# Forming the state-space branch's gated output (g + 1) * y on GpSimd instead of VectorE

**Trace summary.** The page is one execution under the profiler, slowest core; times in us unless marked ns, Lnnn a source line. Parts: engine busy times, 40 slices in busy tenths (PEclk is TensorE's granted clock), DMA queues, the critical chain, the costliest instruction groups (busy, mean ns, idle before and its releaser), DMA issues.

```text
span 3306.5 us, 55287 instructions; the slowest of 8 cores (3279.3 to 3306.5 us)
## 1 busy us (share of the span) xinstructions
PE 2978.5 (90%) x16755; PEld 1330.5 (40%) x16755; DVE 2196.7 (66%) x4029; ACT 2454.0 (74%) x3113; POOL 414.7 (13%) x581
## 2 busy tenths in 40 slices
PE   4998777777999999999999999999999999899889
PEld 2455455333344433433343334333433334333334
DVE  3783399446864786478746874679457855786676
ACT  3455477766889887888888788888888889887432
POOL 1000000011110112011201120012100210111112
PEclk8999889888999999999999999999999999999989
DMA  8777875697336333433354335333533435233543
GB/s 224 164 206 214 226 119 119 137 181 150 105 111 198 93 115 106 156 123 105 106 176 137 93 96 178 126 90 112 166 122 100 128 118 176 59 91 99 184 109 115
DMA packets 463254, 448.83 MB, mean 136 GB/s; under 512 B 30024, under 2 KB 431576, under 8 KB 459864
## 3 DMA queue, kind: packets, MB, share of 16 engines
q1 hardware_dynamic: 439056, 418.95, 42.5%
q0 software_dynamic: 23744, 26.32, 6.0%
q10 hardware_dynamic: 168, 0.04, 0.0%
HBM read 416.95 MB, written 80.74 MB: 151 GB/s over the span
## 4 chain that ended last, share of the span: by engine, by line
PE 67%; ACT 9%; issue 8%; DVE 7%; DMA 5%; SPq 2%; POOL 1%; DVEq 0%; ACTq 0%; POOLq 0%
PE pp L1253 7%; PE pp L1352 6%; PE pp L1066 6%; PE pp L1355 6%; PE pp L1262 5%; PE pp L1070 4%; PE pp L1337 4%; PE pp L1305 4%; PE pp L1075 4%; PE pp L1204 3%; PE pp L1062 3%; PE pp L1212 3%; PE pp L1110 2%; ACT att_mem L1507 2%; PE pp L1246 1%
## 5 line engine op out<-in xcount | busy, mean ns | idle before, releaser
L1515 ACT ACTIVATE att_mem<-pp 128x1024 bf16<-128x1024 f32 (+2 forms) x576 | 548.8, 953 | 205.2 <-PE pp L1355 201.5
L1500 ACT ACTIVATE att_mem<-pp 128x1024 bf16<-128x1024 f32 (+2 forms) x576 | 548.4, 952 | 201.9 <-PE pp L1341 74.2
L1507 ACT ACTIVATE att_mem<-att_mem 128x1024 bf16<-128x1024 bf16 (+2 forms) x576 | 566.1, 983 | 0.4
L1862 DVE TENSOR_TENSOR att_mem<-att_mem 128x1024 bf16<-128x1024 bf16 (+3 forms) x512 | 337.4, 659 | 300.2 <-ACT att_mem L1507 296.3
L1253 PE MATMUL pp<-work 128*128 128x512 bf16 x1408 | 364.5, 381 | 20.6 <-DVE work L2042 15.9
L1352 PE MATMUL pp<-att_mem,ntri 128*128 128x512 bf16 (+3 forms) x1152 | 336.6, 375 | 41.6 <-ACT att_mem L1507 40.3
L1066 PE MATMUL pp<-work 128*128 128x512 bf16 x1408 | 363.7, 381 | 0.0
L2122 POOL TENSOR_TENSOR work<-work 128x512 bf16<-128x512 f32 x176 | 227.3, 1322 | 815.5 <-ACT work L1606 605.0
L1355 PE MATMUL pp<-att_mem,nones 128*128 128x512 bf16 (+2 forms) x1088 | 315.3, 373 | 0.0
L1337 PE MATMUL pp<-att_mem 64*128 64x512 bf16 (+3 forms) x1152 | 218.6, 375 | 88.4 <-ACT att_mem L1515 85.9
L2036 DVE SCALAR_TENSOR_TENSOR work<-pp,cols,work 128x511 f32<-128x511 f32 x352 | 260.9, 741 | 18.2 <-ACT work L1600 17.0
(11 more groups left out here) (270 smaller groups left out, 4724.1 us busy)
## 6 DMA issues: line engine op xcount, KB each, us to landing
work<-up_bf SPq DMA_DIRECT2D x176, 512.0 KB, 5.6
work<-x SPq DMA_DIRECT2D x64, 512.0 KB, 7.1
work<-w_in_bf SPq DMA_DIRECT2D x32, 1024.0 KB, 8.5
work<-down_bf SPq DMA_DIRECT2D x32, 1024.0 KB, 5.4
work<-w_out_bf SPq DMA_DIRECT2D x16, 1024.0 KB, 6.4
work<-xq_bf SPq DMA_DIRECT2D x16, 1024.0 KB, 7.0
work<-xo_bf SPq DMA_DIRECT2D x16, 1024.0 KB, 6.5
out<-work SPq DMA_DIRECT2D x32, 512.0 KB, 5.3
```

The costliest lines, as they stand in the source:

```text
L1500: act.activation(out=ew_sb[n % 4][:, :, c0:TT], in_=pz[:, :, c0:TT], func=AF.Exp).then_inc(*up("act_e", n))
L1507: act.activation(out=sp_sb[n % 2][:, :, c0:TT], in_=ew_sb[n % 4][:, :, c0:TT], func=AF.Ln, bias=1.0).then_inc(*up("act_sp", n))
L1515: act.activation(out=ew_sb[n % 4][:, :, c0:TT], in_=pz[:, :, c0:TT], func=AF.Exp).then_inc(*up("act_w", n))
L1862: dve.tensor_tensor(out=rn[:, :, c1:TT], in0=ro[:, :, c1:TT], in1=s_[:, :, c1:TT], op=ALU.add).then_inc(*up("dve_R", n))
```

**Timings so far.**

- time, median of 3 runs: 3305.64 us (3304.74 to 3308.63)
- the profiled execution's own time: 3308.07 us
- span of its slowest core (core 3): 3306.5 us; the cores 3279.3 to 3306.5 us
- busy over the span, slowest core: TensorE 90%, ScalarE 74%, VectorE 66%, GpSimd 13%
- chain of work that ended last: TensorE 67%, ScalarE 9%, issue 8%, VectorE 7%, DMA 5%
- gated outputs (L1939, VectorE): 32, 33.7 us busy, 434.2 us to 663.7 us; 26 of them end before 600 us

**Computes.**

```python
def s5_branch(u, ...):                      # u: (B, 4096, 512)
    ...
    _, states = lax.associative_scan(_linear_recurrence_combine, (decay, bu), axis=1)
    y = jnp.einsum('gcp,bsgp->bsgc', c_mat, states).real
    y = y + d_skip * ug
    y = jax.nn.gelu(y.reshape(b, s, SSM_WIDTH))
    return y * jax.nn.sigmoid(y @ w_glu + b_glu)
...
o_ssm = s5_branch(...)
merged = gate_attn * (o_attn @ w_branch_attn) + gate_ssm * (o_ssm @ w_branch_ssm)
```

**Change tried.** Each `gy` unit moves to GpSimd, where it is two instructions: g * y into g's buffer, and then + y, with the reordering of the tokens, into the output. The waits that named VectorE's semaphore for it now name GpSimd's, and the table of estimated durations loses 0.96 for VectorE and gains 3.0 for GpSimd.

```diff
-DVE_US = {..., "unr": 1.30, "gy": 0.96, "gm": 2.06, ...}
+DVE_US = {..., "unr": 1.30, "gm": 2.06, ...}
...
-        return {"am": 1.32, "begin": 1.1, "pl": 0.7, "pn": 0.7}.get(k, 1.0)
+        return {"am": 1.32, "begin": 1.1, "pl": 0.7, "pn": 0.7, "gy": 3.0}.get(k, 1.0)
...
             elif k == "yc":
-                for w in need("act", ("pe_f", "yt", t, i), ("dve_ssm", "gy", t - 2, 3) if t >= 2 else None):
+                for w in need("act", ("pe_f", "yt", t, i), ("pool_ssm", "gy", t - 2, 3) if t >= 2 else None):
...
             elif k == "gt":
-                for w in need("act", ("pe_f", "glu", t, co), ("dve_ssm", "gy", i // 4, i % 4) if i >= 0 else None, ("dve_c", "hbglu")):
+                for w in need("act", ("pe_f", "glu", t, co), ("pool_ssm", "gy", i // 4, i % 4) if i >= 0 else None, ("dve_c", "hbglu")):
...
-            elif k == "gy":        # in VectorE's program
-                t, co = a
-                for w in need("dve", ("act_ssm", "gt", t, co), ("act_ssm", "yc", t, co), os_name(t - 2 if t < NT - 1 else t - 1) if t >= 2 else None):
-                    dve.wait_ge(*w)
-                dve.scalar_tensor_tensor(out=osb[t % 2 if t < NT - 1 else 0][:, co, :].rearrange("p (k j) -> p k j", j=4), in0=th[t][co % 2].rearrange("p (j k) -> p k j", j=4), scalar=1.0,
-                                         in1=ygT[(t + 1) % 2][:, co, :].rearrange("p (j k) -> p k j", j=4), op0=ALU.add, op1=ALU.mult).then_inc(*up("dve_ssm", "gy", t, co))
...
+            elif k == "gy":        # in GpSimd's program
+                t, co = a
+                g, y = th[t][co % 2], ygT[(t + 1) % 2][:, co, :]
+                for w in need("pool", ("act_ssm", "gt", t, co), ("act_ssm", "yc", t, co)):
+                    pool.wait_ge(*w)
+                pool.tensor_tensor(out=g, in0=g, in1=y, op=ALU.mult).then_inc(*up("pool_ssm", "gm", t, co))
+                for w in need("pool", ("pool_ssm", "gm", t, co), os_name(t - 2 if t < NT - 1 else t - 1) if t >= 2 else None):
+                    pool.wait_ge(*w)
+                pool.tensor_tensor(out=osb[t % 2 if t < NT - 1 else 0][:, co, :].rearrange("p (k j) -> p k j", j=4), in0=g.rearrange("p (j k) -> p k j", j=4),
+                                   in1=y.rearrange("p (j k) -> p k j", j=4), op=ALU.add).then_inc(*up("pool_ssm", "gy", t, co))
...
             elif k == "osst":
-                for w in need("sp", ("dve_ssm", "gy", t, 3)):
+                for w in need("sp", ("pool_ssm", "gy", t, 3)):
...
             # "ldw", weight loads into slots of the dense stages
-                    for w in need("sp", ("pe_f", "ip", NT - 1, 15), ("dve_ssm", "gy", NT - 2, 3) if slot_of[a] == 4 else ...
+                    for w in need("sp", ("pe_f", "ip", NT - 1, 15), ("pool_ssm", "gy", NT - 2, 3) if slot_of[a] == 4 else ...
```

More of the change, by code:

```diff
@@ L542 @@
 ACT_US = {"c1": 0.6, "gelu": 0.5, "yc": 0.6, "gt": 0.6, "gx": 0.6, "gl": 1.0, "ge": 1.0, "pn": 1.25, "xx": 1.15, "ge4": 1.85}
-DVE_US = {"rot": 1.25, "scan": 1.41, "unr": 1.30, "gy": 0.96, "gm": 2.06, "pq": 1.50, "pr": 1.28, "px": 0.75, "th": 1.22, "xm": 0.93, "xn": 1.45, "xe": 0.69, "c1": 0.80, "c2": 0.74, "c3": 0.86, "ch": 0.15}
+DVE_US = {"rot": 1.25, "scan": 1.41, "unr": 1.30, "gm": 2.06, "pq": 1.50, "pr": 1.28, "px": 0.75, "th": 1.22, "xm": 0.93, "xn": 1.45, "xe": 0.69, "c1": 0.80, "c2": 0.74, "c3": 0.86, "ch": 0.15}
 SP_US = {"uld": 2.1, "kv": 1.4, "gains": 1.5, "side": 1.1}
@@ L2224, in sp_program @@
                 else:
-                    for w in need("sp", ("pe_f", "ip", NT - 1, 15), ("dve_ssm", "gy", NT - 2, 3) if slot_of[a] == 4 else os_name(5) if slot_of[a] == 3 else ("pe_f", "y", 3 + 2 * slot_of[a], 1, 1) if slot_of[a] < 2 else None):
+                    for w in need("sp", ("pe_f", "ip", NT - 1, 15), ("pool_ssm", "gy", NT - 2, 3) if slot_of[a] == 4 else os_name(5) if slot_of[a] == 3 else ("pe_f", "y", 3 + 2 * slot_of[a], 1, 1) if slot_of[a] < 2 else None):
                         sp.wait_ge(*w)
```

**Predicted.** The prediction took VectorE to bound the state-space stage. From 3305.6 us it took 18 us passed on and added 2 us of costs, giving 3289.6 us; forecast 3290 us, 8 times in 10 between 3279 and 3304.

**Outcome.** Change in run time: +1.3%.

| | before | after |
|---|---|---|
| ratio of the times, 95% interval | 1 | 1.0132 [1.0110, 1.0154] |
| undisturbed runs | 3304.74 to 3318.77 us | 3349.92, 3353.83, 3356.11 us |
| profiled execution's own time | 3308.07 us | 3353.83 us |
| span of its slowest core | 3306.5 us (core 3) | 3352.3 us (core 5) |
| busy, slowest core: VectorE, GpSimd | 2196.7, 414.7 us | 2226.2, 526.1 us |

The kernel is slower by 1.3%, about 44 us. In some executions of a program like this the cores of one die show a lower clock and take longer; three of the six runs of the changed kernel were such, and ratios and means here leave them out.

What follows compares the result with a forecast made beforehand.

Steps and rivals of the forecast that it cites:

- VectorE sets the pace of the state-space stage, busy 29.4 of 30 us: State-space stage: VectorE is the bound, busy 29.38 and 29.36 of 30 us; one half tile takes 13.79 us.
- 26 instructions of 1.0 us leave it: VectorE's full stretch: 26 of 32 gated-output instructions leave, lowering its bound by 26 us, a half tile to about 11.8 us.
- 0.7 of it, 18 us, is passed on to the end: State-space stage: other bounds come close, so about 0.7 of the 26 us removed from VectorE, 18 us, shortens the kernel.
- the chain through the three banks: State-space stage: outputs, GELU behind a table load, transposes, GLU matmuls and tanh must fit in one half-tile period.
- GpSimd beside VectorE costs another 1 us: State-space stage: GpSimd running beside VectorE may lengthen VectorE's work a little, 1 us in all.
- The two operations take near 3 us: GpSimd's two added operations a piece, with a wait between them: near 3 us, 6 us a half tile, engine nearly empty.
- Later results cost 1 us at the tail: Last six pieces, where VectorE is idle: each result comes about 2 us later, costing 1 us.
- A new order can give or cost a few us: All engines: their static order is laid out anew, which can give or cost a few us.
- The strongest way to a slower kernel: GpSimd slows VectorE's scans and multiplies by a third, 2 us a half tile, 13 times; near 3315 us; slower chance 0.10.
- the relief: VectorE's full stretch: the 26 us of gated-output work taken off VectorE by the change.

**Why the prediction was wrong.**

The main cause of the slowdown: while GpSimd reads SBUF, VectorE instructions with two operands in SBUF stand still until it is done, and VectorE was the engine that set the pace. Moving an instruction of 1.05 us off VectorE put 1.41 + 2.19 = 3.60 us of GpSimd reads beside it, which stopped VectorE for about 2.4 us each. With GpSimd filling the same buffers for nearly as long, but reading nothing, the kernel took 1.0006 of the time before in place of 1.0132, and the state-space stage 202.8 us in place of 245.2 us (209.5 us before). With GpSimd reading constant tables beside the unchanged kernel, nobody waiting for it, it took 1.0192.

Point by point:

- **VectorE sets the pace of the state-space stage, busy 29.4 of 30 us.** Right, and it stayed so: 29.4 and 29.5 us of 30 afterwards. But TensorE and ScalarE follow close behind, as the third point shows.
- **26 instructions of 1.0 us leave it.** Right as a count and a size. From 430 to 600 us VectorE was busy 165.4 us before, 27.5 us of it for the 26 gated outputs. The rest of that work took 200.7 us from 430 to 640 us after. So 200.7 - (165.4 - 27.5) = 62.8 us of standing still came in, 2.4 us for each of the 26 outputs. Less the 27.5 us that left, that is 35 us; the stage grew by 36 us on the mean.
- **0.7 of it, 18 us, is passed on to the end.** Wrong by itself. With the gated output on VectorE cut to 8 columns the stage became 8.3 us shorter, a third of the 23 us removed, and the kernel took 0.9998 of the time (0.9963 to 1.0032). VectorE then waited 6.9 us for the matmuls that fill the banks it rotates, 0.4 us before: the chain through the three banks, which the prediction had named, lies closer than it counted on. Busy times of 22 and 24 us in 30 were taken for slack on TensorE and ScalarE; here the chain had less slack than they say.
- **GpSimd beside VectorE costs another 1 us.** This is the step that failed, and it decided the sign. Between GpSimd filling and GpSimd reading the stage differs by 245.2 - 202.8 = 42 us. The prediction had no row for it and took "a little", 1 us in all, where 62.8 us came in. But a place that shows it was in the trace of the kernel before, in the MLP of a later tile. GpSimd multiplies there four times in a row, and VectorE's addition of two SBUF operands, L1862, takes 1.27 us when it meets them and 0.68 us when it doesn't, while its instructions that read PSUM run on at 0.74 us:

```profile
1241.20 4.95 POOL L2122 TENSOR_TENSOR work<-work 128x512 bf16<-128x512 f32 x4 [18.65 <-ACT work L1606]
```

```profile
1244.23 0.74 DVE L2036 SCALAR_TENSOR_TENSOR work<-pp,cols,work 128x511 f32<-128x511 f32 x1
1245.44 1.27 DVE L1862 TENSOR_TENSOR att_mem<-att_mem 128x1024 bf16<-128x1024 bf16 x1 [0.46 <-ACT att_mem L1507]
...
1249.45 0.68 DVE L1862 TENSOR_TENSOR att_mem<-att_mem 128x1024 bf16<-128x1024 bf16 x1
```

- **The two operations take near 3 us.** Right where VectorE does little: 1.15 to 1.17 and 1.92 to 1.96 us at 658 to 662 us, 3.1 us. In the full stretch the means were 1.41 and 2.19 us, 3.6 us, as GpSimd has to wait there too. The second is longer for its reordered reads: in order it took 1.405 us there, and the kernel then took 1.0074 of the time before in place of 1.0132, so about 19 us came back for 20 us of GpSimd time.
- **Later results cost 1 us at the tail.** Not settled. With only the last tile's four gated outputs on GpSimd the kernel took 1.0003 (0.9975 to 1.0030) of the time; with all but these on GpSimd, 1.0127 (1.0083 to 1.0170). The stretch from the gates to the MLP took 207.8 us and 210.2 us in these two, 205.6 us before and 217.3 us in the changed kernel; why it is 12 us longer there stays open.
- **A new order can give or cost a few us.** TensorE and ScalarE have the same order in both programs, so it gave and cost nothing.
- **The strongest way to a slower kernel** was the nearest: GpSimd's work slows VectorE. But it named the scans and multiplies alike, by a third, and the scans kept their length (1224 and 1204 ns, before 1225 and 1208), as they hardly met a GpSimd read. It was sized at 2 us a half tile, which only eats the relief, for 3315 us; the stop is 4.8 us a half tile, net of the two removed instructions 4.8 - 2 x 1.05 = 2.7 us, for about 3350 us. Given 0.10, it was the case to be priced before all others, since the change puts one engine's SBUF reads beside another's that is full.

The Trainium skill states this in "SBUF — State Buffer", section "Who interferes with whom": a VectorE instruction with two SBUF inputs contends with a GpSimd instruction that reads SBUF, not with one that only writes it, and the one that comes second waits for the whole of the other. The traces agree: a step of the inverse rotation with two SBUF operands (L1923) took 1772 ns on the mean beside reads and 685 ns beside fills, and the rotation L1882, with one operand in PSUM, took 0.69 us while a GpSimd read ran beside it. By that rule the change had little chance, as the GpSimd time that it adds is over three times the VectorE time that it removes, and most of VectorE's work in the stage has two SBUF operands.

**What to carry to other kernels.**

Elementwise work on two SBUF operands can't be unloaded from a full VectorE onto GpSimd by counting busy time: price it at up to GpSimd's duration put onto VectorE (here 2.4 us for 3.6 us), unless VectorE reads PSUM meanwhile. Look in the trace at hand for one place where the two engines already meet, and compare the same instruction with and without the other engine beside it. And before moving work off the engine that sets the pace, cut that work to a few columns and time it: here this would have told that there was nothing to win that could be measured.

**What the runs showed of the hardware that was not expected.**

- The profile books the standing still inside the stopped instruction: an operation on 128x8 elements shows 1.91 us, where it takes 0.16 us. A mean duration that grows while the size is unchanged is the sign to look for.
- The stop is mutual and goes by turns. Between two GpSimd instructions a VectorE instruction slips in, and the next GpSimd one is held meanwhile: the second operation (L2098) mostly takes 2.1 to 2.5 us beside a full VectorE, and 1.94 to 1.96 us at 662 and 689 us, beside one that does little. The first (L2095) goes from 1.16 to 1.42 or 1.60 us.
- Copies and casts with a single SBUF operand were stopped too: the 128x256 copies of L1864 took 1081 ns on the mean beside GpSimd's reads, 209 ns before; the cast L1931 took 1.14 us beside a GpSimd read, and beside fills alone its mean was 224 ns and that of L1930 248 ns, against 179 ns for both in the kernel before. Fills are not entirely free for them.
- Reading with a step of 128 elements costs GpSimd much: 2.19 us against 1.41 us in order, and where VectorE does little 1.92 to 1.96 us against 1.15 us. In "GPSIMD Engine Reference", section "Performance pitfalls for Q7 kernels", the Trainium skill gives about half more time for reads with a step of over 8 bytes. The means in the full stretch, 2.188 / 1.405 = 1.56, are near that, though they hold waits for VectorE; without these it is 1.94 / 1.15 = 1.7.
